# Reordering the small work around TensorE's products in a hybrid decoder layer

### What does this kernel compute?

```python
h = (_standardize(x) * (1.0 + scale) + shift).astype(dt)      # scale, shift, gate = c @ w_mod + b_mod
proj = h @ w_in[l]                                            # 1024 x 9216
o_a = _stick_breaking(q_a, k_a, v_a)                          # 8 heads of 64
o_b = _hgrn2(jax.nn.silu(q_b), f_b, i_b, lbs[l])              # 4 heads, 128 x 128 state
y_c = post_c * _short_conv(pre_c * u_c, conv_w[l]) * jax.nn.silu(z_c)
merged = (sigmoid(g_a) * (y_a @ w_branch[l, 0]) + sigmoid(g_b) * (y_b @ w_branch[l, 1])
          + sigmoid(g_c) * (y_c @ w_branch[l, 2]))
r = alpha * x + (1.0 + gate) * (merged @ w_out[l])
x = _standardize(r) * ln_g[l] + ln_b[l]
```

### What was edited?

In the prefix, the pair of tiles 6 and 7 is normalised within the first four products instead of behind the fourth, and the following pairs move up. The low-part work of the sixth depth step and of `split_keys(3)` is reordered. GpSimd takes `decay` ahead of its weight split, and ScalarE issues the store of an input product right behind its own `take`. In the mixers, GpSimd splits unit 2 ahead of waiting for the stored forget gates, and the sigmoid and the product of the last unit are done in two halves. The semaphores of the second stage are cleared in the third.

```diff
...
 ORDER += [(c, k) for c in range(2, NK) for k in range(KD)]
 MADE = {p: i + 1 for i, p in enumerate(ORDER)}
 
-NORMALISE_AT = {3: 3, 5: 4, 8: 5, 12: 6, 13: 7}
+
+NORMALISE_AT = {3: 4, 7: 5, 12: 6, 13: 7}
 
 SHARED = 2
 SUM_SHIFT_AT = {9: (0,), 10: (1,), 12: (2, 3), 13: (4, 5), 14: (6, 7)}
...
                 normalise(pair)
             for k in range(KD):
                 modulate(0, k)
-                if k in (1, 4, 5):
-                    split_keys({1: 1, 4: 2, 5: 3}[k])
+                if k in (1, 4):
+                    split_keys({1: 1, 4: 2}[k])
                 if k == 4:
                     tile_statistics(5)
+                if k == 5:
                     roots(2)
                     normalise(2)
+                    split_keys(3)
                 for i in SECOND.get(k, ()):
                     modulate(1, i)
+                if k == 6:
+                    tile_statistics(7)
+            roots(3)
             keys = 0
             for n in range(NPROD):
                 kind, u, b, c = PRODUCTS[n]
...
                     if AGAIN_AT[r] == n - 2:
                         high_again(r)
                 take(n)
+                if n == 0:
+                    normalise(3)
                 for j in range(SPLIT_HERE):
                     if LAST_OF[A_PIECES[j][0] - 2] == n:
                         split(j)
-                if n:
+                if n and PRODUCTS[n - 1][0] != "i":
                     store(n - 1)
                 if n in NORMALISE_AT:
                     tile_statistics(2 * NORMALISE_AT[n] + 1)
...
                 if keys < len(F_PRE) and F_PRE[keys] <= n - 2:
                     take_keys(keys)
                     keys += 1
-            store(NPROD - 1)
+                if kind == "i":
+                    store(n)
             for s in range(12):
                 act.wait_ge(stored[s], 16 * sum(DMAS[n] for n in range(NPROD) if place(n) == s))
 
...
             variance(1)
             invert(1)
             for k in range(KD):
-                if k in (1, 2, 3, 4, 6):
+                if k in (1, 2, 3, 4):
                     scale_column(k + 1)
                 if k == 0:
                     split_keys(0)
                 low_part(0, k)
-                if k in (1, 4, 5):
-                    split_keys({1: 1, 4: 2, 5: 3}[k])
+                if k == 4:
+                    variance(2)
+                if k in (1, 4):
+                    split_keys({1: 1, 4: 2}[k])
                 if k == 0:
                     scale_column(1)
                 if k == 2:
                     tile_statistics(4)
                 if k == 4:
-                    scale_column(6)
-                    variance(2)
                     invert(2)
+                if k in (5, 6):
+                    scale_column(k + 1)
+                if k == 5:
+                    split_keys(3)
                 for i in SECOND.get(k, ()):
                     low_part(1, i)
+                if k == 6:
+                    tile_statistics(6)
+            variance(3)
             for n in range(NPROD):
                 kind, u, b, c = PRODUCTS[n]
                 if n == 1:
...
                         low_part(MODULATE_AT[n], k)
                 if kind in "kv":
                     take_low(n)
+                    if n == 0:
+                        invert(3)
                     for j in range(SPLIT_HERE):
                         if LAST_OF[A_PIECES[j][0] - 2] == n and (j < LOW_BY_DVE or j % 2 == 0):
                             split(j)
...
             extra_low()
             for n in range(NPROD):
                 kind, u, b, c = PRODUCTS[n]
+                if kind == "f" and c < NC - 1:
+                    decay(F_PRE.index(n))
                 for j in range(LOW_BY_DVE + 1, SPLIT_HERE, 2):
                     if LAST_OF[A_PIECES[j][0] - 2] == n:
                         split(j)
...
                         low_again(r)
                 if n == N_KEYS + NT:
                     level_masks()
-                if kind == "f" and c < NC - 1:
-                    decay(F_PRE.index(n))
             pool.wait_ge(halo_done, 2)
 
 
...
         s_done, scored, blocks_copied = s_("s_done"), s_("scored"), s_("blocks_copied")
         ends_done, k_turned, kT_done, st_done, state_done = s_("ends_done"), s_("k_turned"), s_("kT_done"), s_("st_done"), s_("state_done")
         o_done, sq_done, ms_done, root_done, inv_done = s_("o_done"), s_("sq_done"), s_("ms_done"), s_("root_done"), s_("inv_done")
-        bias_summed, bias_done = s_("bias_summed"), s_("bias_done")
+        bias_summed, bias_done, half_done = s_("bias_summed"), s_("bias_done"), s_("half_done")
         gated, yb_done, conv_step, prod_step = s_("gated"), s_("yb_done"), s_("conv_step"), s_("prod_step")
         y_hi_done, y_lo_done, y_end_done = s_("y_hi_done"), s_("y_lo_done"), s_("y_end_done")
         block = ctx.enter_context(nc.Block())
...
         CONV_STEPS = 2 * TAPS + 1
         SIGMOIDS = [U_QB, U_QB + 1, U_ZB, U_ZB + 1, U_ZC, U_ZC + 1, U_ZA, U_ZA + 1]
         position = B_UNITS.index
+
+        LAST_HALF = B_STEPS - KD - 1
+        assert B_UNITS[-1] == SIGMOIDS[-1]
 
         def raw_of(i):
 
...
                                   k_ == 0, k_ == KD - 1)
                 if r == STEPS - 1:
                     mm.then_inc(unit_done, 1)
+                elif n == LAST_HALF:
+                    mm.then_inc(half_done, 1)
 
             def diagonal():
                 pe.wait_ge(prepared, 2)
...
                     act.wait_ge(unit_taken, position(SIGMOIDS[n - 1]) + 1)
                 nc.scalar.activation(sig[:], acc[i % 2][:, :, 0:OWN], ACT.Sigmoid).then_inc(sig_done, 1)
 
+            def last_sigmoid(b):
+                i, n = len(B_UNITS) - 1, len(SIGMOIDS) - 1
+                if b == 0:
+                    act.wait_ge(half_done, 1)
+                    act.wait_ge(unit_taken, position(SIGMOIDS[n - 1]) + 1)
+                else:
+                    act.wait_ge(unit_done, i + 1)
+                nc.scalar.activation(sig[:, b, :], acc[i % 2][:, b, 0:OWN], ACT.Sigmoid).then_inc(sig_done, 1)
+
             def high_queries(i):
                 act.wait_ge(unit_done, i + 1)
                 u = B_UNITS[i] - U_QA
...
             split(1)
             for n in range(B_STEPS + STEPS):
                 i, r = divmod(n, STEPS)
+                if n == LAST_HALF + 2:
+                    last_sigmoid(0)
                 if r == 1 and i:
-                    if B_UNITS[i - 1] in SIGMOIDS:
+                    if i == len(B_UNITS):
+                        last_sigmoid(1)
+                    elif B_UNITS[i - 1] in SIGMOIDS:
                         sigmoid(i - 1)
                     elif B_UNITS[i - 1] in (U_QA, U_QA + 1):
                         high_queries(i - 1)
...
                 n = SIGMOIDS.index(B_UNITS[i])
                 dve.wait_ge(sig_done, n + 1)
                 nc.vector.tensor_tensor(out, acc[i % 2][:, :, 0:OWN], sig[:], ALU.mult).then_inc(unit_taken, 1)
+
+            def last_silu(b):
+                i, n = len(B_UNITS) - 1, len(SIGMOIDS) - 1
+                dve.wait_ge(sig_done, n + 1 + b)
+                nc.vector.tensor_tensor(za[:, 2 * (B_UNITS[i] % 2) + b, :], acc[i % 2][:, b, 0:OWN], sig[:, b, :], ALU.mult
+                                        ).then_inc(unit_taken, 1)
 
             def convolve(n):
 
...
             split(1)
             for n in range(B_STEPS + STEPS):
                 i, r = divmod(n, STEPS)
-                if r == 1 and i:
+                if n == LAST_HALF + 2:
+                    last_silu(0)
+                if n == B_STEPS + 1:
+                    last_silu(1)
+                elif r == 1 and i:
                     take(i - 1)
                 if r == 1 and 1 <= i < len(B_UNITS):
                     split(i + 1)
...
                                             ).then_inc(y_end_done, 1)
             dve.wait_ge(y_end_done, 1)
             dve.wait_ge(bias_done, 2)
+            dve.wait_ge(unit_taken, len(B_UNITS) + 1)
 
         @block.gpsimd
         def _(pool):
...
             for i in range(2):
                 nc.gpsimd.memset(k_left[i][:], 0.0).then_inc(set_up, 1)
             nc.clear_and_free_semaphores(g["of_first_stage"])
+            split(2)
             pool.wait_ge(hg_loaded, 32)
             nc.gpsimd.tensor_scalar(k[:], f[:], -1.0, 1.0, ALU.mult, ALU.add).then_inc(prepared, 1)
-            split(2)
             for n in range(B_STEPS + STEPS):
                 i, r = divmod(n, STEPS)
                 if r == 1 and 1 < i < len(B_UNITS):
...
                 nc.gpsimd.tensor_tensor(total[:, two, :], total[:, two, :], tmp[n % 2][:], ALU.add).then_inc(summed, 1)
 
             split(1)
+            nc.clear_and_free_semaphores(g["of_second_stage"])
             for n in range(SLOTS):
                 if n < NA:
                     weights(n)
...
         with nc.sbuf_tensor("k_raw", [P, T], F32) as k_raw:
             pass
```

(2 more changed lines are left out.)

### What does the profiler show before the change?

How to read it: one execution, slowest core, us unless ns; L and a number is a source line. 1 busy time by engine, 2 the same in 40 slices (tenths; PEclk the granted TensorE clock), 3 DMA queues, 4 the chain that set the end, 5 groups by cost and what they waited for, 6 DMA issues and landing times. The chain is left out here.

```text
span 793.7 us, 14064 instructions; the slowest of 8 cores (784.9 to 793.7 us)
## 1 busy us (share of the span) xinstructions
PE 757.7 (95%) x5648; PEld 717.5 (90%) x5648; DVE 479.1 (60%) x690; ACT 361.3 (46%) x610; POOL 288.8 (36%) x265
## 2 busy tenths in 40 slices
PE   7897999999999989999999999999999999999995
PEld 5687889999998889988899999999899999999994
DVE  5765679756643320034300599858678887888587
ACT  4456545533231131211211332444778788878441
POOL 0000007658221120111200655335576767697020
PEclk9999999999999999999999999999999999999998
DMA  8988365564450020020200746775777694780571
GB/s 239 313 286 223 107 151 127 170 205 143 145 164 29 1 67 2 1 67 1 67 1 1 246 149 164 205 197 156 165 188 180 168 225 129 181 228 27 163 262 54
DMA packets 56963, 111.05 MB, mean 140 GB/s; under 512 B 5057, under 2 KB 31937, under 8 KB 55874
## 3 DMA queue, kind: packets, MB, share of 16 engines
q1 hardware_dynamic: 41488, 90.20, 40.8%
q10 hardware_dynamic: 15410, 19.96, 8.2%
HBM read 89.16 MB, written 18.87 MB: 136 GB/s over the span
## 5 line engine op out<-in xcount | busy, mean ns | idle before, releaser
L85 PE MATMUL a_acc<-w_hi,a_hp_hi 128*128 128x256 f32 x448 | 128.5, 287 | 0.0
L85 PE MATMUL a_acc<-w_lo,a_hp_hi 128*128 128x256 f32 x448 | 126.4, 282 | 0.0
L85 PE MATMUL a_acc<-w_hi,a_hp_lo 128*128 128x256 f32 x448 | 126.0, 281 | 0.0
L85 PE MATMUL a_acc<-a_hp_hi,w_hi 128*128 128x512 f32 (+1 forms) x284 | 102.5, 361 | 6.6 <-DVE a_hp_lo L857 3.8
L85 PE MATMUL a_acc<-a_hp_lo,w_hi 128*128 128x512 f32 (+1 forms) x284 | 99.0, 348 | 0.0
L85 PE MATMUL a_acc<-a_hp_hi,w_lo 128*128 128x512 f32 (+1 forms) x284 | 99.0, 348 | 0.0
L2174 POOL TENSOR_TENSOR c_hit<-c_hit,c_left 128x512 f32<-128x512 f32 (+1 forms) x64 | 74.2, 1161 | 47.0 <-DVE c_left L2035 45.4
L77 POOL TENSOR_TENSOR w_lo<-w_raw,w_hi 128x1024 fp32r<-128x1024 f32 x20 | 51.1, 2557 | 105.8 <-ACT w_hi L71 105.8
L85 PEld LDWEIGHTS a_acc<-w_hi,a_hp_lo 128*128 128x128 f32 x448 | 84.6, 189 | 0.0
L85 PEld LDWEIGHTS a_acc<-w_hi,a_hp_hi 128*128 128x128 f32 x448 | 84.4, 188 | 0.0
L85 PEld LDWEIGHTS a_acc<-w_lo,a_hp_hi 128*128 128x128 f32 x448 | 84.2, 188 | 0.0
(11 more groups left out here) (292 smaller groups left out, 2121.3 us busy)
## 6 DMA issues: line engine op xcount, KB each, us to landing
w_raw<-in_w_all SPq DMA_DIRECT2D x50, 512.0 KB, 5.5
a_arena<-in_x SPq DMA_DIRECT2D x16, 512.0 KB, 11.6
values<-a_ev ACTq DMA_DIRECT2D x32, 256.0 KB, 3.3
b_raw<-in_w_all SPq DMA_DIRECT2D x16, 512.0 KB, 5.0
c_second_raw<-in_w_all SPq DMA_DIRECT2D x14, 512.0 KB, 7.1
a_arena<-in_w_mod SPq DMA_DIRECT2D x10, 512.0 KB, 4.6
a_rows<-in_w_mod SPq DMA_DIRECT2D x9, 512.0 KB, 18.4
k_hl<-keys SPq DMA_DIRECT2D x8, 512.0 KB, 9.7
```

The source lines that it names most:

```text
L85: mm = nc.tensor.matmul(out, a, b, start=start and n == 0, stop=stop and n == 2)
```

### What were the times without the change?

| | |
|---|---|
| median of 3 runs | 799.15 us (795.03 to 824.99) |
| profiled execution, its own time | 795.47 us |
| its span, slowest core | 793.7 us (cores 784.9 to 793.7) |
| granted clock of the cores | 0.989 to 0.997 |
| TensorE busy | 757.7 us, 95% |
| VectorE, ScalarE, GpSimd busy | 479.1, 361.3, 288.8 us |
| DMA | 111.05 MB, mean 140 GB/s |

### What happened to the run time?

New time over old: 0.9855, so faster.

The kernel after takes 786.99 us in the median of 4 runs, the kernel before 797.68 us. The ratio of comparable runs is 0.9855, 95% interval 0.982 to 0.989: 1.45% faster. That is inside the forecast range (781 to 796 us) and close to the forecast of 788.5 us. In some executions of either kernel, and in most of the experiments', two or more cores are granted a lower clock for a stretch (often 0.81 from about 25 to 190 us, near 0.957 in the mean of the span) and take some 12 us longer or more, so only executions or cores without it are compared.

What follows compares the result with a forecast made beforehand. TensorE was taken to bound all three stages, busy 757.7 of 793.7 us. Terms 5.1 + 0.5 + 2.2 + 1.7 + 1.4 + 0.6 = 11.5 us, taken as 10.5 us, gave 788.5 us; range 781 to 796 us.

Steps and rivals of the forecast that it cites:

- Order of pairs: Key products of the prefix: normalising tiles 6 and 7 at the start and the next pair two products earlier wins 5.1 us.
- a crowded start: First products of the prefix: the work pulled in there keeps about 1 us of the 1.4 + 2.9 + 1.8 us.
- the clock term: Key products: a stretch of 30 us with its clock granted at 0.94 costs some 1.8 us, mostly won back.
- The earlier modulation at the sixth depth step: First products of the prefix: modulating earlier gives the other 0.9 us of low-part waits, of which 0.5 us is counted.
- a rival: First product group: statistics and normalisation hold back low parts, gaps bring half clock, about 803 us; no separate chance given.
- GpSimd's decay ahead of its weight split: Prefix: decay taken before the weight split frees TensorE's turn of the keys, 2.2 us in two waits.
- The inputs' stores at once: Prefix: storing inputs at once starts the transfer one product earlier and should end the state sum's 1.7 us wait.
- GpSimd's early split of unit 2 in the mixers: Second stage: the early split(2) takes away 1.4 us of TensorE's waits.
- The last unit by halves: End of the mixers: halving a 0.6 us sigmoid and its product wins 0.6 us of a 1.8 us boundary wait.
- Clearing the second stage's semaphores in the third: Third stage: the clearing lies on GpSimd, off the chain, with no gain counted.

### Why was the prediction right, and where a step missed?

The main cause of the gain (10.7 us between the medians, 1.45% by the ratio of comparable runs) is the new order of pairs, above all that the pair of tiles 6 and 7 is normalised before TensorE comes to turn it. The order of pairs alone measured 5.0 +- 1.8 us, with only the order undone the kernel lost 5.0 +- 1.2 us again, and with tiles 6 and 7 early but the next pairs as before it was 3.7 +- 0.9 us faster. The waits of TensorE between 60 and 100 us fell from 4.7 to 1.0 us in the mean of the cores, with up to 1.0 us of clock beside them. What held TensorE up is seen on ScalarE and TensorE of the kernel before (core 3):

```profile
62.10 0.63 PE L461 MATMUL a_tp<-ident,a_arena 128*128 128x128 f32 x4 [1.39 <-ACT a_arena L598]
...
63.66 1.06 ACT L608 ACTIVATE a_left<-a_arena 128x1024 f32<-128x1024 f32 x1 [1.12 <-DVE a_hp_lo L882]
...
66.94 1.24 ACT L598 ACTIVATE a_arena<-a_arena,a_shift,a_rstd 128x1024 f32<-128x1024 f32 x1 [0.43 <-DVE a_shift L845]
...
68.36 0.83 ACT L644 ACTIVATE a_hp_hi<-a_tp,a_mod 128x256 fp32r<-128x256 f32 x2
...
69.85 0.36 PE L85 MATMUL a_acc<-a_hp_hi,w_hi 128*128 128x256 f32 x1 [2.94 <-DVE a_hp_lo L857]
```

TensorE turns tiles 6 and 7 from 62.10 us on, but ScalarE does the statistics of the next pair from 63.66 us and its scaling until 68.2 us, and modulates the turned tiles only from 68.36 us. ScalarE and VectorE do their work in the order in which it is written. The Trainium skill, "Perfetto Trace Analysis", section "Tensor Engine Instruction (MATMUL, LD_WEIGHTS)", calls these engines strict first in, first out; the trace agrees, as the modulation of the turned tiles waited behind the other pair's statistics and scaling.

- Order of pairs: 5.1 us were forecast (waits of 1.4 us before the turn and 2.9 us behind it, 1.8 us of clock, less 1 us for a crowded start). The mechanism is right. The 5.0 us measured stand against 5.6 us, as that kernel also had the earlier modulation of the next point. The terms are those of the slowest core: the clock term was 1.8 us there, where 16 matmuls at the lower clock lost 1.5 us, and at most 1.0 us in the mean of the cores; and 0.8 us of waits for the low parts stay between 60 and 100 us. The mechanism is confirmed by the kernel in which tiles 8 and 9 were merely normalised two products later. Its wait of 2.9 us vanished, a wait of 2.1 us came up at the next turn, and 1.4 +- 1.0 us was gained. A pair that is only pushed back is missed later; taking the late pair early is what pays.
- The earlier modulation at the sixth depth step (the first four products run over eight such steps) was to give back 0.5 of 0.9 us of waits for low parts: this step failed. The wait did not shrink, it moved. The waits for low parts of 0.4 to 1.0 us are gone, and so is, in the mean, 0.4 us of wait for the normalised third pair. In their place every core waits 1.7 us at the eighth depth step. From 22 to 60 us all waits together stay at 3.0 us before and 2.9 us after (0.3 us of the 3.0 are waits for tiles 6 and 7 that began before 60 us on two cores). I had allowed 1 us for a crowded start, in the term of the order. Where the 1.7 us comes from is seen on ScalarE and TensorE after (core 3):

```profile
42.21 0.84 ACT L645 ACTIVATE a_hp_hi<-a_tp,a_mod 128x256 fp32r<-128x256 f32 x2 [1.49 <-PE a_tp L462]
...
42.94 1.06 ACT L609 ACTIVATE a_left<-a_arena 128x1024 f32<-128x1024 f32 x1
...
44.12 1.15 ACT L612 ACTIVATE a_left<-a_arena,a_mv 128x1024 f32<-128x1024 f32 x1
...
45.58 1.42 ACT L645 ACTIVATE a_hp_hi<-a_st,a_mod 128x512 fp32r<-128x512 f32 x3
...
47.11 0.50 PE L85 MATMUL a_acc<-a_hp_hi,w_hi 128*128 128x512 f32 x1 [1.70 <-DVE a_hp_lo L866]
```

  The mean and the squares of tile 7 take ScalarE from 42.94 to 45.4 us, ahead of the modulation that TensorE needs for the eighth step. The forecast had named a rival: statistics and normalisation among the first products hold back the low parts there, and the kernel ends slower. This mechanism is real, but it is worth 1.7 us and not the whole gain, and no core's clock fell behind it more than before (0.9625 before and 0.985 after between 30 and 60 us, mean of the cores). Whether the statistics could stand one step later without harm was not tried.
- GpSimd's decay ahead of its weight split, 2.2 us of wait: right, and on all 8 cores. The inputs' stores at once, 1.7 us: the wait is gone, but the size is that of the slowest core. Over the cores that wait was 0 to 1.7 us, 0.45 us in the mean. The two together, without the rest, gave 2.2 +- 1.7 us where 3.9 us had been summed.
- GpSimd's early split of unit 2 in the mixers, 1.4 us: right in kind, again the slowest core's number, 0.56 us in the mean before and 0.09 us after (0.7 us on one core). The last unit by halves, 0.6 us: the border wait fell by 0.24 us only, from 1.75 to 1.51 us. The mixers' part alone, with the clearing of semaphores, measured 1.7 +- 0.9 us, against 2.0 us summed. The last sigmoid and product, before (core 3):

```profile
556.93 0.60 ACT L1298 ACTIVATE b_sig<-b_acc 128x512 f32<-128x512 f32 x1 [3.29 <-PE b_acc L85]
557.63 0.69 DVE L1373 TENSOR_TENSOR za<-b_acc,b_sig 128x512 f32<-128x512 f32 x1 [2.92 <-ACT b_sig L1298]
...
558.61 0.20 POOL L2158 MEMSET c_later<- 128x128 f32 x1 [1.61 <-POOLq L1099]
```

  and after:

```profile
546.09 0.38 ACT L1330 ACTIVATE b_sig<-b_acc 128x256 f32<-128x256 f32 x1 [2.50 <-PE b_acc L85]
546.51 0.42 DVE L1414 TENSOR_TENSOR za<-b_acc,b_sig 128x256 f32<-128x256 f32 x1 [2.31 <-ACT b_sig L1330]
...
547.52 0.20 POOL L2205 MEMSET c_later<- 128x128 f32 x1 [1.37 <-POOLq L1117]
```

  The sigmoid goes from 0.60 to 0.38 us and the product from 0.69 to 0.42 us: half the columns are not half the time. And from the product's end to the next stage it takes 0.3 us before and 0.6 us after, so 0.3 of the 0.5 us saved is given back at the border. The Trainium skill, "ScalarE: Activation LUTs", section "What ACT_TABLE_LOAD costs", gives 186 ns plus 0.833 ns for each column; an estimate by that page is 0.61 and 0.40 us, and the trace agrees.
- Clearing the second stage's semaphores in the third was forecast as off the chain and worth nothing. This was too little: from VectorE's last instruction to the end of the span the kernels without it take 3.4 to 3.6 us, and those with it 3.0 to 3.2 us, on every core, some 0.4 us less. That the clearing does it is the likely reading, not shown, as it was not run by itself.
- The third stage was otherwise forecast to stay as it was: 235.4 and 235.2 us in the median core. On core 3 it took 2.6 us longer (237.8 us), with 3.3 us of waits in the last products (0.7 us before). All waits of the stage were 3.5 us before and 4.7 us after in the mean of the cores, and 3.6 to 4.6 us in the kernels of the experiments, with or without each part. So I do not put it down to the change, and what decides it stays open.
- The total: 11.5 us summed, 10.5 us forecast; measured were 10.7 us between the medians of the slowest core, 8.4 us between the spans of the slowest core in the two profiled executions, and 8.7 us between their mean spans. That it fits so well owes something to luck. Three of the four executions of the kernel before lie between 795.0 and 799.2 us, so its median alone is uncertain by more than the 0.2 us of the fit. Terms read on the slowest core were too large for the others, the early steps gave less than counted, and the end gave some 0.4 us that was not counted. Of the 8.7 us, 5.3 us are in the waits that the profile names. The mean clock of 0.9955 instead of 0.9925 is worth at most 2.4 us of 785. About 1 us is in neither, and some 0.4 us of it is the shorter end.

### What carries over to other kernels?

Where helper engines feed TensorE in program order, list for each piece of their work what else stands ahead of it when its input is ready. Move the piece with slack, and check the next user of what was moved, since a wait pushed back comes up there. Count a wait behind which the clock falls as more than its length, and read each wait on all cores before adding it up: two of the waits summed here (1.7 and 1.4 us) were 0 on some cores.

### What did the runs show of the hardware?

A gap of TensorE does not cost every core the same. A wait of 2.9 to 3.0 us, ending at 67 to 71 us, was on seven of the eight cores of before. Behind it core 0 ran for over 5 us and core 3 for over 3 us at a granted clock of 0.50, and cores 1, 4, 5 and 7 kept a clock of 1.00 from 60 to 100 us. On core 2 the clock fell to 0.50 for some 3 us behind a wait of 2.2 us at 60 us, and stayed at 1.00 behind one of 1.4 us at 68 us. What decides it is not shown here.

The two cores of a pair differ steadily. In the kernel before the slower core of an undisturbed pair took 793.8 us in the mean and the faster 786.2 us, and in the kernel after 783.1 and 778.2 us. In the profiled execution of before, where the two cores of a pair differ by 5.0 to 8.1 us, 3.6 to 5.2 us of this are there at the end of the prefix (430.7 to 436.6 us by core). So the slowest core, which is timed, is mostly the one of a pair that falls behind in the first part. Why one of the two falls behind was not tried.
